# Dilated projections of 512 columns over one half of the tokens, in place of 256 columns over both

## The diff under test

Per head set the order of the nine projections becomes: group 0 queries and keys for the first half of the tokens, the same for the second half, group 2's values (as before, 256 columns for both halves), groups 1 and 2 queries and keys in the same two halves, then values of groups 0 and 1 in two halves. A paired projection uses two chunks of four row blocks x 512 columns (256 of either matrix, loaded by two DMAs), and both chunks stay in use until the second half is through. There are still nine chunks per head set. Norm, rotation and transposition work on queries and keys of one half at a time. High halves get four places in place of three, raw chunks five in place of six, throughout the kernel. The diff, cut to its core:

```diff
-NRAW = 6
-NW = 3
-FIRST = 6
+NRAW = 5
+NW = 4
+FIRST = 5
...
             self.sp.wait_ge(self.lin, c - NRAW)
+        if tag == "pair":
+            at = nn // 2
+            self.sp.e.dma_start(dst[:, :, 0:at], src[0].rearrange("(k p) n -> p k n", p=128)).then_inc(*self.raws[c % NRAW].up((c, "left")))
+            self.sp.e.dma_start(dst[:, :, at:nn], src[1].rearrange("(k p) n -> p k n", p=128)).then_inc(*self.raws[c % NRAW].up(c))
+            return
         self.sp.e.dma_start(dst, src.rearrange("(k p) n -> p k n", p=128)).then_inc(*self.raws[c % NRAW].up(c))
...
-    DIL_TURN = {2: (0, 0), 4: (1, 0), 5: (0, 1), 7: (1, 1), 8: (0, 2), 9: (1, 2)}
+    DIL_WORK = [("qk", 0, 0), ("qk", 0, 1), ("v2", 0, 0), ("qk", 1, 0), ("qk", 1, 1), ("qk", 2, 0), ("qk", 2, 1), ("v01", 0, 0), ("v01", 0, 1)]
+    DIL_TURN = {2: 0, 4: 1, 5: 3, 7: 4, 8: 5, 9: 6}
+
+    def dil_rows(self, i):
+
+        kind, g, tb = self.DIL_WORK[i]
+        return g, tb, i % 2
...
+        chunks = []
+
         def proj(hs, i):
-            g, kind = divmod(i, 3)
-            c0 = kind * 3072 + g * 1024 + hs * 256
+            nonlocal chunks
+            kind, g, tb = self.DIL_WORK[i]
             b = i % 2
-            self.pe_tokens(w_in[:, c0:c0 + 256], "dil", 1, b, 256, ("dil", hs, i))
-            self.empties([b], (self.evac, ("dil", "v", hs, g)) if kind == 2 else (self.emptied, ("dil", kind, hs, g)))
+            if kind == "v2":
+                self.pe_tokens(w_in[:, 8192 + hs * 256:8448 + hs * 256], "dil", 1, b, 256, ("dil", hs, i))
+                self.empties([b], (self.evac, ("dil", "v", hs, i)))
+                return
+            if tb == 0:
+                c0, c1 = (6144, 7168) if kind == "v01" else (g * 1024, 3072 + g * 1024)
+                cols = [slice(c + hs * 256, c + hs * 256 + 256) for c in (c0, c1)]
+                chunks = [self.pe_chunk([w_in[k0 * 128:k0 * 128 + 512, n] for n in cols], 4, 512, "pair") for k0 in (0, 4)]
+            xs = slice(tb * 128, tb * 128 + 128)
+            for j, (c, wh, wl) in enumerate(chunks):
+                for k in range(4):
+                    kt = 4 * j + k
+                    pe.wait_ge(self.lo, c)
+                    pe.wait_ge(self.xl, ("dil", kt))
+                    if kt == 0:
+                        self.pe_bank(b)
+                    m = self.mm3(PS[:, b, :], (self.XH[1][:, kt, xs], self.XL[1][:, kt, xs]), (wh[:, k, :], wl[:, k, :]), kt == 0, kt == KT - 1)
+                if tb:
+                    m.then_inc(*self.lin.up(c))
+            if tb == 0:
+                m.then_inc(*self.firsts.up(("dil", hs, i)))
+            else:
+                self.lin.name(("dil", hs, i))
+            self.empties([b], (self.evac, ("dil", "v", hs, i)) if kind == "v01" else (self.emptied, ("dil", hs, i)))
...
 
         def turn(hs, i):
             nonlocal spare
-            kind, g = self.DIL_TURN[i]
+            at = self.DIL_TURN[i]
+            g, tb, _ = self.dil_rows(at)
             b = spare = 11 - spare
-            pe.wait_ge(self.rotated, ("dil", kind, hs, g))
+            pe.wait_ge(self.rotated, ("dil", hs, at))
             self.pe_bank(b)
-            for pair in range(2):
-                for tb in range(2):
-                    o = pair * 256 + tb * 128
-                    m = self.tr(PS[:, b, o:o + 128], QR[kind][:, tb * 256 + pair * 128:tb * 256 + pair * 128 + 128])
-            m.then_inc(*self.turned.up(("dil", kind, hs, g)))
-            self.bank_of["dil", kind, hs, g] = b
-            self.empties([b], (self.evac, ("dil", kind, hs, g)))
+            for kind in range(2):
+                for pair in range(2):
+                    o = kind * 256 + pair * 128
+                    m = self.tr(PS[:, b, o:o + 128], QR[tb][:, o:o + 128])
+            m.then_inc(*self.turned.up(("dil", hs, at)))
+            self.bank_of["dil", hs, at] = b
+            self.empties([b], (self.evac, ("dil", hs, at)))
...
-                    pe.wait_ge(self.evac, ("dil", "v", hs, g))
+                    pe.wait_ge(self.evac, ("dil", "v", hs, 2))
+                    pe.wait_ge(self.evac, ("dil", "v", hs, 8))
...
-            g, kind = divmod(i, 3)
+            kind, g, tb = self.DIL_WORK[i]
             b, hb = i % 2, hs % 2
-            act.wait_ge(self.lin, ("dil", hs, i))
-            if kind == 2:
+            act.wait_ge(self.lin if tb or kind == "v2" else self.firsts, ("dil", hs, i))
+            if kind != "qk":
                 act.wait_ge(self.powd, ("dil", "square"))
                 if hs > 1:
                     act.wait_ge(self.weighed, ("dil", hs - 2, 7))
-                for tb in range(2):
-                    t = act.e.activation(self.aV[hb][:, g, 256 * tb:256 * tb + 256], PS[:, b, 256 * tb:256 * tb + 256], ACT.Copy, scale=self.TR[:, 4 + tb:5 + tb])
-                t.then_inc(*self.evac.up(("dil", "v", hs, g)))
+                if kind == "v2":
+                    for x in range(2):
+                        t = act.e.activation(self.aV[hb][:, 2, 256 * x:256 * x + 256], PS[:, b, 256 * x:256 * x + 256], ACT.Copy, scale=self.TR[:, 4 + x:5 + x])
+                else:
+                    t = act.e.activation(self.aV[hb][:, 0:2, 256 * tb:256 * tb + 256], PS[:, b, :].rearrange("p (g c) -> p g c", g=2), ACT.Copy, scale=self.TR[:, 4 + tb:5 + tb])
+                t.then_inc(*self.evac.up(("dil", "v", hs, i)))
...
         def rotate(hs, i):
-            g, kind = divmod(i, 3)
-            b = i % 2
-            C, Sn = self.tA[kind]
-            x, a, q = f(XR[kind]), f(T1[kind]), f(QR[kind])
-            bc = lambda t, d0, d1: t[:, :, d0:d1].unsqueeze(2).to_broadcast([128, 2, 4, d1 - d0])
+            g, tb, b = self.dil_rows(i)
+            C = self.tAB[:, :, 0, 64 * tb:64 * tb + 64].unsqueeze(2).to_broadcast([128, 2, 4, 64])
             dve.wait_ge(self.norm, ("dil", hs, i))
-            dve.e.tensor_tensor(h8(XR[kind]), h8(PS[:, b, :]), rs.unsqueeze(2).to_broadcast([128, 8, 64]), ALU.mult).then_inc(*self.emptied.up(("dil", kind, hs, g)))
-            dve.wait_ge(self.emptied, ("dil", kind, hs, g))
-            dve.e.tensor_tensor(a, x, bc(C, 0, 64), ALU.mult).then_inc(*self.v_step.up(("dil", "cos", hs, i)))
+            dve.e.tensor_tensor(h8(XR[tb]), h8(PS[:, b, :]), rs.unsqueeze(2).to_broadcast([128, 8, 64]), ALU.mult).then_inc(*self.emptied.up(("dil", hs, i)))
+            dve.wait_ge(self.emptied, ("dil", hs, i))
+            dve.e.tensor_tensor(f(T1[tb]), f(XR[tb]), C, ALU.mult).then_inc(*self.v_step.up(("dil", "cos", hs, i)))
             dve.wait_ge(self.v_step, ("dil", "cos", hs, i))
             dve.wait_ge(self.p_step, ("dil", "sin", hs, i))
-            dve.e.tensor_tensor(q, q, a, ALU.add).then_inc(*self.rotated.up(("dil", kind, hs, g)))
+            dve.e.tensor_tensor(QR[tb], QR[tb], T1[tb], ALU.add).then_inc(*self.rotated.up(("dil", hs, i)))
...
                 if (hs, g) > (0, 0):
-                    pool.wait_ge(self.turned, ("dil", kind, hs, g - 1) if g else ("dil", kind, hs - 1, 2))
+                    at = {0: (5, 6), 3: (0, 1), 5: (3, 4)}[i - tb][tb]
+                    pool.wait_ge(self.turned, ("dil", hs if g else hs - 1, at))
```

More of the change, by code:

```diff
@@ L145 @@
     "lo", "r_dve", "col", "xl", "mean", "diag", "rstd", "gated", "prod", "res", "maxed", "rotated", "emptied", "o_done", "v_step", "y_dve", "mod",
-    "ones", "sq", "powd", "mul", "hl", "p_step", "norm",
+    "firsts", "ones", "sq", "powd", "mul", "hl", "p_step", "norm",
 ]
@@ L167, in __init__ @@
         self.v_step, self.y_dve, self.mod = s["v_step"], s["y_dve"], s["mod"]
+        self.firsts = s["firsts"]
         self.ones, self.sq, self.powd, self.mul, self.hl = s["ones"], s["sq"], s["powd"], s["mul"], s["hl"]
@@ L266, in phase_views @@
         self.aV = [v(H, 1536 * i, [128, 1536]).rearrange("p (g c) -> p g c", g=3) for i in range(2)]
-        self.aQK = [[v(H, 3072 + 1536 * (2 * i + w), [128, 1536]).rearrange("p (g c) -> p g c", g=3) for w in range(2)] for i in range(2)]
+        self.aQKT = [v(H, 3072 + 3072 * i, [128, 3072]).rearrange("p (w g c) -> p w g c", w=2, g=3) for i in range(2)]
+        self.aQK = [[t[:, w] for w in range(2)] for t in self.aQKT]
         self.aSM = [v(H, 9216 + 768 * i, [128, 768]) for i in range(2)]
@@ L326, in phase_views @@
         self.tA = [[TAB[:, 256 * w + 128 * x:256 * w + 128 * x + 128].rearrange("p (b d) -> p b d", b=2) for x in range(2)] for w in range(2)]
+        self.tAB = TAB[:, 0:512].rearrange("p (w x c) -> p w x c", w=2, x=2)
         self.tB = [[TAB[:, 512 + 192 * w:512 + 192 * w + 192].rearrange("p (b d) -> p b d", b=2),
@@ L1270, in scores @@
                     k = self.aQK[hb][1][rows, g, pair * 256:pair * 256 + n]
-                    for p in range(3):
-                        pe.wait_ge(self.evac, ("dil", 0, hs, p))
-                        pe.wait_ge(self.evac, ("dil", 1, hs, p))
+                    for at in self.DIL_TURN.values():
+                        pe.wait_ge(self.evac, ("dil", hs, at))
                     if tb and i == 2 and s == s0:
```

(32 more changed lines are left out.)

## What the kernel has to compute

```python
def dilated_window_attention(x, pos, w_in, q_gain, k_gain, w_out):
    B, S, _ = x.shape                       # S = 256, x is 1024 wide
    q, k, v = jnp.split(x @ w_in, 3, axis=-1)
    shp = (B, S, A_GROUPS * A_HEADS, A_HEAD_DIM)
    q = rope(rmsnorm(q.reshape(shp), q_gain), pos)
    k = rope(rmsnorm(k.reshape(shp), k_gain), pos)
    v = v.reshape(shp)
    for g, (window, dilation) in enumerate(A_PATTERNS):
        sl = slice(g * A_HEADS, (g + 1) * A_HEADS)
        o, lse = _dilated_band(q[:, :, sl], k[:, :, sl], v[:, :, sl], window, dilation)
        ...
    wts = jax.nn.softmax(jnp.stack(lses, axis=0), axis=0)
    o = jnp.einsum('gbsh,gbshd->bshd', wts, jnp.stack(outs, axis=0))
    return o.reshape(B, S, A_HEADS * A_HEAD_DIM) @ w_out
```

## The kernel as it stood

| what | before |
|---|---|
| time, median of 3 runs (lowest to highest) | 2334.01 us (2333.86 to 2335.16) |
| the profiled execution's own time / its span | 2335.86 us / 2334.5 us |
| busy TensorE / VectorE / ScalarE / GpSimd | 2268.3 / 1208.1 / 982.5 / 509.4 us |
| granted clock of TensorE, mean | 0.992 |
| matmuls of 256 columns WH with XH in the dilated layer's form | 864, mean 293 ns |
| DVE splits of chunks, L459 | 281, mean 2348 ns |
| first head set: matmuls over ones that fill a wait, from 275.97 us | 3.74 us |
| first head set: last transposition, from 280.46 us | 0.66 us |
| GpSimd's chain L1553 to L1562, of the projection summed at 233.64 us | 234.40 to 236.88 us |
| longest single wait of TensorE for L1486, and all such waits | 1.6 us, 5.4 us |
| DMA share, 990 to 1050 us (modulation weights) and mean rate | 0.91, 316 GB/s |
| w_mod loads, issue to landing | 48 of 1 MB, median 6.9 us |

### Profiler output for the unedited kernel

The page is one execution under the profiler, slowest core; times in us unless marked ns, Lnnn a source line. Parts: engine busy times, 40 slices in busy tenths (PEclk is TensorE's granted clock), DMA queues, the critical chain, the costliest instruction groups (busy, mean ns, idle before and its releaser), DMA issues.

```text
span 2334.5 us, 38558 instructions
## 1 busy us (share of the span) xinstructions
PE 2268.3 (97%) x17069; PEld 2071.5 (89%) x17069; DVE 1208.1 (52%) x1461; ACT 982.5 (42%) x1182; POOL 509.4 (22%) x445
## 2 busy tenths in 40 slices
PE   9999999998999999899999999999999999999998
PEld 9999999978999999757999977798888888778998
DVE  5655566656555555366655546462132265565443
ACT  5433444444443443354444356443223234554442
POOL 3112343421221221131222021002202210241221
PEclk9999999999999999999999999999999999999999
DMA  8555433455555555599555411123223232214552
GB/s 277 178 175 167 150 130 127 130 193 161 183 173 190 179 182 169 188 315 328 177 187 170 135 55 37 37 74 124 92 91 108 90 120 92 73 55 158 184 181 73
DMA packets 205249, 344.78 MB, mean 148 GB/s; under 512 B 8845, under 2 KB 69498, under 8 KB 205082
## 3 DMA queue, kind: packets, MB, share of 16 engines
q1 hardware_dynamic: 205082, 342.31, 44.5%
HBM read 341.24 MB, written 1.05 MB: 147 GB/s over the span
## 4 chain that ended last, share of the span: by engine, by line
PE 82%; DVE 7%; POOL 5%; ACT 3%; issue 1%; DMA 1%; SPq 0%; DVEq 0%; POOLq 0%; ACTq 0%
PE PS L473 79%; PE PS L489 3%; DVE WL L459 2%; ACT WH L443 1%; POOL small L1560 1%; POOL TMP L1569 1%; POOL small L1558 1%; DVE TMP L1486 1%; DVE XL L648 1%; DMA raw<-in_b_w_out 0%; POOL TMP L1570 0%; DVE small L1464 0%; DVE TMP L1491 0%; POOL al L3267 0%; POOL TMP L2825 0%
## 5 line engine op out<-in xcount | busy, mean ns | idle before, releaser
L459 DVE TENSOR_TENSOR WL<-raw,WH 128x2048 fp32r<-128x2048 f32 (+2 forms) x281 | 656.7, 2348 | 664.2 <-ACT WH L443 664.1
L473 PE MATMUL PS<-XH,WH 128*128 128x256 f32 (+1 forms) x2368 | 696.9, 294 | 4.3 <-ACT R L739 1.2
L473 PE MATMUL PS<-XH,WL 128*128 128x256 f32 (+1 forms) x2368 | 694.1, 293 | 0.0
L473 PE MATMUL PS<-XL,WH 128*128 128x256 f32 (+1 forms) x2368 | 694.1, 293 | 0.0
L443 ACT ACTIVATE WH<-raw 128x2048 fp32r<-128x2048 f32 (+2 forms) x281 | 519.7, 1859 | 341.2 <-PE PS L473 335.5
L473 PEld LDWEIGHTS PS<-XH,WH 128*128 128x128 f32 x2368 | 453.9, 192 | 16.3 <-issue 4.1
L473 PEld LDWEIGHTS PS<-XL,WH 128*128 128x128 f32 x2368 | 453.9, 192 | 8.8
L473 PEld LDWEIGHTS PS<-XH,WL 128*128 128x128 f32 x2368 | 453.8, 192 | 8.8
L473 PE MATMUL PS<-WH,XH 128*128 128x256 f32 (+2 forms) x944 | 282.7, 299 | 9.9 <-DVE TMP L1486 5.4
L473 PE MATMUL PS<-WH,XL 128*128 128x256 f32 (+2 forms) x944 | 275.6, 292 | 0.0
L473 PE MATMUL PS<-WL,XH 128*128 128x256 f32 (+2 forms) x944 | 275.5, 292 | 0.0
(11 more groups left out here) (259 smaller groups left out, 2584.0 us busy)
## 6 DMA issues: line engine op xcount, KB each, us to landing
raw<-in_ffn_w_in SPq DMA_DIRECT2D x88, 1024.0 KB, 5.2
raw<-in_w_mod SPq DMA_DIRECT2D x48, 1024.0 KB, 6.9
raw<-in_ffn_w_out SPq DMA_DIRECT2D x40, 1024.0 KB, 5.0
raw<-in_a_w_in SPq DMA_DIRECT2D x36, 1024.0 KB, 5.0
raw<-in_w_mlp_in SPq DMA_DIRECT2D x32, 1024.0 KB, 5.5
raw<-in_w_mlp_out SPq DMA_DIRECT2D x32, 1024.0 KB, 5.1
raw<-in_gla_w_in SPq DMA_DIRECT2D x12, 1024.0 KB, 5.1
raw<-in_attn_w_qkv SPq DMA_DIRECT2D x6, 1024.0 KB, 5.1
```

What stands on the lines that cost most here:

```text
L459: dve.e.tensor_tensor(self.WL[j % NRAW][:, 0:nk * nn], self.raw[j % NRAW][:, 0:nk * nn], wh.bitcast(F32), ALU.subtract).then_inc(*self.lo. ...
L473: return self.pe.e.matmul(out, l, r, start=start, stop=stop, skip_group_check=skip)
```

## Expected

It took TensorE to bound the kernel, busy 2268 of 2334.5 us. Its terms, -7.8 + 4 + 3 + 1 - 1, gave about -1 us, so 2333 us, with 2325 to 2343 us in 8 of 10 cases.

## Measured

The kernel now needs 1.4% more time.

| what | before | after |
|---|---|---|
| time, median (lowest to highest) | 2334.16 us (2333.86 to 2335.16, 4 runs) | 2367.82 us (2365.23 to 2369.23, 4 runs) |
| profiled execution, own time / span | 2335.86 / 2334.5 us | 2365.23 / 2363.9 us |
| busy TensorE, matmuls | 2268.3 us, 17069 | 2267.7 us, 16301 |

The kernel is slower: the ratio is 1.0142, with an interval of 1.0127 to 1.0157. The 768 matmuls that were to go are gone, and yet TensorE is busy just as long: some of its matmuls run at the lower clock. It also waits more: without work it is for 96.2 us of its span, against 66.2 before.

A forecast was written before the change was run, and what follows sets the result against it.

The forecast's parts named there:

- a raw place fewer may hold back the loads: Where DMA is at 0.91, from 990 us, five raw places in place of six were estimated to cost 1 us.
- The saving on matmuls: Per head set of the dilated layer, 192 matmuls of 512 columns replace 384 of 256: 2.6 us saved, 10.4 for four.
- The first head set gives nothing back: In the dilated layer's first head set VectorE keeps the pace: 2.6 us not gained and about 4 us lost.
- The 3.74 us of fill: Behind the first head set's projections, fill that used to lie inside a wait now adds to the about 4 us delay.
- The other three sets: The dilated layer's three later head sets gain 7.8 us at most from fewer matmul starts.
- bunched chains: Four successive query and key chains, about 9 us of VectorE against 7 of TensorE per step, cost 1 us a set.
- The fourth high place: A fourth place for high halves lets ScalarE split earlier, which gives 1 us back.

## Review

### Why the prediction was wrong

The prediction was 2333 us, within 2325 to 2343 us, with about even chances for both directions; the time is 2367.82 us, against 2334.16 before.

**Main cause: the raw place that was given up, 22.8 us.** A raw place is one of the buffers of 1 MB that a weight load fills; a split is the pair of instructions, one on ScalarE and one on VectorE, that make the high and the low half out of it. With five raw places and four for high halves, and the dilated layer as it was, the kernel took 2357.22 us against 2334.40 us for the kernel before on the same chip. With five and three it took 2362.08 us. The new form with the old places cost 9.1 us more than before, so the two parts make 31.9 of the 33.7 us. The prediction had the term ("a raw place fewer may hold back the loads"), but put it at 1 us, and this is the step that failed. It looked for the cost where DMA is busiest, from 990 us. From 988 to 1080 us the kernel with five places falls behind by 0.8 us only, and by 3.6 us at the layer border that ends this stretch.

A load starts when the place's last chunk is used up. With five places that is one chunk later, and a chunk takes TensorE 5.76 us in the feed-forward layers. In the middle of those layers there was slack for that: from 760 to 945 us TensorE lost nothing. At the border of two layers there was none, because ScalarE and VectorE execute in program order and the code puts splits of the next layer's weights ahead of the residual update or root that closes this one. The late load stops the split, the split stops the closing work, and TensorE has nothing to multiply. On VectorE one such wait was 16.96 us; the update behind it came 6.4 us later, relative to the update ahead of it, than before, and TensorE stood for 5.99 us, against 0.89. At four borders TensorE fell behind by 5.9, 3.6, 5.9 and 5.9 us.

That this is the mechanism is shown at one border. With one of the two splits there put behind the update, and the places as they were, TensorE fell behind by 0.2 us in place of 5.9, and the kernel went from a ratio of 1.0100 to 1.0062. At the other three the trace also has a split that waits for its load with work behind it that TensorE needs, but no split was moved there, so that all of the 22.8 us come about in this way isn't shown.

The Trainium skill states in "PSUM — Partial Sum Buffer", section "Engine vs sequencer instructions", that the queues of ScalarE, VectorE and GpSimd are strict FIFO. The traces agree: VectorE's update started 2.21 us after the start of the split ahead of it in the kernel before, with five places and with the split moved.

**The clock: not in the sum.** Half of this loss isn't waiting. With five raw and four high places TensorE was without work 10.1 us longer and busy 10.4 us longer, with the same 17069 matmuls. From 945 to 960 us, around the wait of 5.99 us, the granted clock was 0.66, against 0.89 before. In the kernel after TensorE is busy as long as before (2267.7 and 2268.3 us) with 768 matmuls fewer. The prediction had no term for this.

**The saving on matmuls: right in size, and lost again.** It was to be 10.4 us. Matmuls of 512 columns start 0.22 to 0.23 us apart where the clock is full, and 768 matmuls fewer are in the trace, so the sum was fair. With the new form and the old places TensorE was busy 5.0 us less in the dilated layer and without work 12.7 us more. The Trainium skill, "TensorE: Matmul & The Clock Gate", section "Wait — 56ns, not 53.3ns?", has 215.7 ns for 512 columns at the upper clock; here it is about 0.2265 us (0.22 and 0.23 between neighbouring rows), and the measurement decides.

**The first head set gives nothing back: right, but its working was in part wrong.** The prediction had VectorE sum a projection every 8.9 us, before and after, and the last transposition of the set 4 us later. The 8.9 us are the distance of neighbours; over the six sums of the set it is about 10 us (49.4 us in all before, 48.9 with the new form and six raw places). So the pace did stay. But the first sum came 3.8 us earlier (220.44 against 224.21 us), which the prediction left out, and the transposition came 2.5 us later (282.98 against 280.46). The 3.74 us of fill, matmuls whose results are never read, were exposed, as forecast: taking them out brought the end of the first overlapped head set forward by 3.3 us.

**The other three sets: wrong sign.** They were to gain 7.8 us less 3 for bunched chains (a chain is the work of ScalarE, VectorE and GpSimd on one projection, which ends by emptying its bank and rotating it). With the new form and the old places the kernel was 9.1 us slower (2343.50 us), and every set that has projections beside it took longer: the first by 2.9 us (78.0 us from that transposition to the copy that ends the set, against 75.1), the others by 1.0 and 2.2 us. One thing was missed and one was too small. A pair needs two low halves before its first pass is through, while splits run two chunks ahead as before: 12.0 us of waits from 220 to 500 us, where there had been none. And the waits for a bank that a chain releases were 10.2 us, against 5.4; that the bunching makes them wasn't tried by itself. With splits one chunk earlier the first kind vanished and the second rose to 15.4 us. The kernel's time stayed (ratio 1.0136 against 1.0142), and so did the period of a middle set (75.2 against 75.3 us). What sets that period isn't shown; the missed low halves alone don't.

**The fourth high place: not measured.** It was to give 1 us. With five raw places the medians are 2357.22 us with four and 2362.08 us with three, and their intervals overlap. Six raw and four high places together would need 8192 bytes more in each partition, where the kernel's layout leaves 408, so that pair wasn't tried.

### What to carry to other kernels

The price of a buffer in a load ring isn't read from the busiest stretch of the DMA queues. Look at layer borders for what stands behind a load in the program order of each engine: with one place fewer every load may start one chunk later, and the work queued behind it pays. A split made ahead of time belongs behind the closing work of a layer wherever its load isn't sure to have landed. A wait of TensorE can cost more than its own length, since the matmuls around it may run at the lower clock. And a saving of 10.4 us on TensorE was worth nothing in a layer where its matmuls wait for chains and splits of other engines: ask first what waits, fills or tails the new order uncovers.

### What the runs showed of the hardware that was not expected

Short waits can cost TensorE twice. In the first head set the granted clock was 0.94 after, against 0.99 before (220 to 282 us). TensorE had waited 1.89 and 1.94 us shortly one after the other, and matmuls of 512 columns then started 0.43 us apart, which is the lower of the two levels. A single wait of 1.61 us in the same place before left the clock at 1.00 (232 to 240 us). At the border behind the latent layer, in the 20 to 25 us ahead of the residual update, the clock was 0.86 with five raw and four high places in the old form and 1.00 in the kernel before. The mean over the kernel went from 0.992 to 0.986.
